# Conformer layer step on 8 cores: eleven convolution taps moved behind the key runs, the last attention turns written out, and extra matmuls in the waits

## The diff under test

The first product is preceded by 20 unread matmuls in place of 10. VectorE applies 52 taps in place of 63 before the runs; between the first runs three follow each of the first three, in place of each of the first four, and in the turns three follow in place of two, until all 84 are done. The low part of run 3 is packed before run 4 is evacuated. ScalarE reports each half of a packed run, and the small copies for the sample move behind the report of the low part. The ten groups of products are added every four taps in place of every five. Turns 12 to 16 (and the sample among them) are written out in an order of their own on three engines: the shares of the last pair of heads go to a buffer of their own (`pT_last`), the weighing of pair 2 is cut in two parts, that of pair 3 goes on both sides of the sample's turn, four unread matmuls stand before the score of turn 12 and four before that of turn 14, and the negation of the last two cast units goes from GpSimd to VectorE.

```diff
@@ -76,7 +76,7 @@
...
-WARM = 10
+WARM, FILL = 20, 4
...
@@ -97,17 +97,17 @@
...
 V_TAPS += [(c, t) for t in range(2, TAPS - GROUPS) for c in range(FT)]
-GROUP_AT = {12 + 5 * g: g for g in range(GROUPS)}
+GROUP_AT = {12 + 4 * g: g for g in range(GROUPS)}
 DVE_TAPS = len(V_TAPS)
-TAPS_U, TAPS_RUN = 5, 63
-RUN_TAPS, TURN_TAPS = 3, 2
-LN_SUM, LN_MEAN, LN_VAR = 7, 9, 12
+TAPS_U, TAPS_RUN = 5, 52
+RUN_TAPS, TURN_TAPS = 3, 3
+LN_SUM, LN_MEAN = 7, 9
 X_BANK = 5
...
 NEGATE_AT = {0: W_QK + 6, 1: W_QK + 7, 4: W_OUT, 5: W_OUT + 1, 8: W_OUT + 2}
-POOL_NEGATES = W_OUT + 3
+DVE_NEGATES = W_OUT + 3
 HIGHS_X1 = [(W_OUT + a, W_OUT + b) for a, b in ((5, 5), (5, 6), (6, 7), (7, 8), (8, 9), (9, 10), (10, 11), (11, 12))]
...
@@ -191,6 +191,7 @@
...
         sx = place(at, "sx", [P, P])
+        pT_last = place(at, "pT_last", [P, 2, 6, OWN])
@@ -265,6 +266,9 @@
...
+        def turned_shares(n):
+            return pT_last if n == FT - 1 else pT
         def bias(h):
...
@@ -283,7 +287,7 @@
...
         lo_landed = [sem(f"lo_landed{i}") for i in range(SLOTS)]
-        negated, negated_pool = sem("negated"), sem("negated_pool")
+        negated, negated_dve = sem("negated"), sem("negated_dve")
         hi_done = sem("hi_done")
...
@@ -314,6 +318,7 @@
...
         keys_done, run_evac, run_hi, run_lo = sem("keys_done"), sem("run_evac"), sem("run_hi"), sem("run_lo")
+        x_packed = sem("x_packed")
         scored, shifted, exped, normed = sem("scored"), sem("shifted"), sem("exped"), sem("normed")
...
@@ -482,13 +487,10 @@
...
-                if n < POOL_NEGATES:
+                if n < DVE_NEGATES:
                     pool.wait_ge(negated, n + 1 - CAST_FROM)
                 else:
-                    pool.wait_ge(hi_landed[n % SLOTS], 16 * cast_count(n))
-                    pool.tensor_scalar(w_lo[:, n % SLOTS, :], w_hi[:, n % SLOTS, :].bitcast(F32), -1.0, None,
-                                       ALU.mult).then_inc(negated_pool, 1)
-                    pool.wait_ge(negated_pool, n + 1 - POOL_NEGATES)
+                    pool.wait_ge(negated_dve, n + 1 - DVE_NEGATES)
                 pool.dma_start(w_lo[:, n % SLOTS, :], w_units[n],
...
@@ -648,7 +650,7 @@
...
-                pe.wait_ge(run_lo, RUNS)
+                pe.wait_ge(x_packed, 2 * FT)
                 for n in range(FT):
...
@@ -666,19 +668,21 @@
...
-            def weigh(n):
-                pe.wait_ge(t_copied, TURN_OF[4 * n + 3] + 1)
-                if n:
-                    pe.wait_ge(out_lo, n)
-                for j in (1, 2, 3, 4, 0, 5):
+            def weigh(n, parts=(1, 2, 3, 4, 0, 5)):
+                if parts[0] == 1:
+                    pe.wait_ge(t_copied, TURN_OF[4 * n + 3] + 1)
+                    if n:
+                        pe.wait_ge(out_lo, n)
+                for j in parts:
                     q0, q1 = {0: (0, P), 5: (P, OWN)}.get(j, (0, OWN))
...
                         c = (2 * n + e) * HD
-                        last = pe.matmul(o_psum[half(e), q0:q1], v[:, j, c:c + HD], pT[:, e, j, q0:q1],
-                                         start=j == 1, stop=j == 5)
-                last.then_inc(pv_done, 1)
+                        last = pe.matmul(o_psum[half(e), q0:q1], v[:, j, c:c + HD],
+                                         turned_shares(n)[:, e, j, q0:q1], start=j == 1, stop=j == 5)
+                if parts[-1] == 5:
+                    last.then_inc(pv_done, 1)
...
@@ -731,7 +735,7 @@
...
             score(0)
-            for t in range(NTURN):
+            for t in range(THREE):
                 if t + AHEAD < RUNS:
...
@@ -739,25 +743,40 @@
...
                     column_mean(bank(7)[:, 0:W], ones_c, ssum[:, 0:W]).then_inc(ln_mean, 1)
-                if t <= THREE:
-                    score(t + 1)
-                if THREE <= t < NTURN - 2:
-                    score(t + 2)
+                score(t + 1)
                 if t and pv_pair(t - 1) is not None:
                     weigh(pv_pair(t - 1))
-                if t == NTURN - 1:
-                    weigh_sample()
                 turn(t)
-                if t == LN_VAR:
-                    for k in range(FT):
-                        pe.wait_ge(ln_squared, k + 1)
-                        last = pe.matmul(bank(7)[:, 0:W], ones_c[:, :], ln_squares(k), start=k == 0, stop=k == FT - 1)
-                    last.then_inc(ln_var, 1)
+            def fill(n):
+                for i in range(n):
+                    pe.matmul(bank(6)[:, 0:P], ones_d[:, :], ident[:, :], start=True, stop=True)
+            pe.wait_ge(out_lo, 2)
+            fill(FILL)
+            score(12)
+            score(13)
+            turn(11)
+            fill(FILL)
+            score(14)
+            turn(12)
+            weigh(2, (1, 2, 3))
+            score(SAMPLE_TURN)
+            turn(13)
+            weigh(2, (4, 0, 5))
+            score(16)
+            turn(14)
+            for k in range(FT):
+                pe.wait_ge(ln_squared, k + 1)
+                last = pe.matmul(bank(7)[:, 0:W], ones_c[:, :], ln_squares(k), start=k == 0, stop=k == FT - 1)
+            last.then_inc(ln_var, 1)
+            turn(SAMPLE_TURN)
+            turn(16)
+            weigh_sample()
+            weigh(3, (1, 2, 3))
             turn_sample()
-            weigh(FT - 1)
+            weigh(3, (4, 0, 5))
             for j in (0, 1, 3, 4, 2):
...
@@ -980,7 +999,7 @@
...
                         last = act.activation(kp[half(e), n % 2, e, c0:c1], kT[half(e), n % 2, c0:c1], ACT.Copy)
-                last.then_inc(run_hi, 1)
+                    last.then_inc(run_hi, 1)
...
@@ -998,10 +1017,10 @@
...
                 n, e = divmod(h, 2)
-                if n and e == 0 and p == 0:
+                if 0 < n < FT - 1 and e == 0 and p == 0:
                     act.wait_ge(pv_done, n)
-                act.activation(pT[:, e, p:p + 5, p * P:(p + 1) * P], src[:, 0:BAND].rearrange("p (j n) -> p j n", j=5),
+                act.activation(turned_shares(n)[:, e, p:p + 5, p * P:(p + 1) * P], src[:, 0:BAND].rearrange("p (j n) -> p j n", j=5),
                                ACT.Copy).then_inc(t_copied, 1)
...
@@ -1022,28 +1041,38 @@
...
             pack_high(AHEAD - 1)
-            for t in range(NTURN):
+            for t in range(THREE):
                 if t + AHEAD < RUNS:
                     pack_high(t + AHEAD)
-                if t + 1 < NTURN:
-                    exponential(t + 1)
+                exponential(t + 1)
                 copy_turned(t)
-                if t + 2 == NTURN:
-                    act.preload_act_table_set(SILU)
-                    act.wait_ge(px_done, 1)
-                    act.activation(sx[:, :], bank(7)[:, 0:P], ACT.Copy).then_inc(px_copied, 1)
                 if t >= 2 and pv_pair(t - 2) is not None:
...
                     negate(NEGATE_AT[t])
-                if t in (LN_MEAN + 1, LN_MEAN + 2):
-                    for k in range(2 * (t - LN_MEAN - 1), 2 * (t - LN_MEAN)):
-                        ln_square(k)
-                if t == LN_VAR + 1:
-                    act.wait_ge(ln_var, 1)
-                    act.activation(ssum[:, 0:W], bank(7)[:, 0:W], ACT.Ln, bias=LN_EPS).then_inc(ln_log, 1)
-                    act.wait_ge(ln_log, 1)
-                    act.activation(ssum[:, 0:W], ssum[:, 0:W], ACT.Exp, scale=-0.5).then_inc(ln_root, 1)
+                if t == LN_MEAN:
+                    ln_square(0)
+                    ln_square(1)
+            for t in (11, 12):
+                exponential(t + 1)
+                copy_turned(t)
+            exponential(14)
+            ln_square(2)
+            ln_square(3)
+            copy_turned(13)
+            exponential(SAMPLE_TURN)
+            take_high(2)
+            copy_turned(14)
+            exponential(16)
+            act.wait_ge(ln_var, 1)
+            act.activation(ssum[:, 0:W], bank(7)[:, 0:W], ACT.Ln, bias=LN_EPS).then_inc(ln_log, 1)
+            act.wait_ge(ln_log, 1)
+            act.activation(ssum[:, 0:W], ssum[:, 0:W], ACT.Exp, scale=-0.5).then_inc(ln_root, 1)
+            copy_turned(SAMPLE_TURN)
+            copy_turned(16)
+            act.preload_act_table_set(SILU)
+            act.wait_ge(px_done, 1)
+            act.activation(sx[:, :], bank(7)[:, 0:P], ACT.Copy).then_inc(px_copied, 1)
             act.wait_ge(px_turned, 1)
...
@@ -1264,21 +1293,24 @@
...
                 n, i, c0, c1, _ = run_of(r)
-                dve.wait_ge(run_hi, r + 1)
                 for e in range(2):
+                    dve.wait_ge(run_hi, 2 * r + e + 1)
                     if i == 0:
-                        r0 = 2 * OWN_S * n + OWN_S * e
-                        dve.tensor_copy(qx[half(e), n, r0:r0 + OWN_S], qT[half(e), OWN:W])
                         last = dve.tensor_tensor(q_lo[half(e), n % 2, e, :], qT[half(e), 0:OWN],
...
                     else:
-                        if i == 3 and e == 0:
-                            dve.tensor_copy(kx[:, n, :], kT[:, n % 2, HALO + OWN:NT])
```

(55 more changed lines are left out.)

## What the kernel has to compute

```python
def trunk_layer(x, kv_past, conv_past, g_mix, w_in, rel_table, w_dw, b_dw, ln_g, ln_b,
                w_out, g_ffn, w_gate, w_up, w_down):
    z = rmsnorm(x, g_mix) @ w_in
    q, k, v, u = jnp.split(z, [ATTN_WIDTH, 2 * ATTN_WIDTH, 3 * ATTN_WIDTH], axis=-1)
    if kv_past is None:
        o_attn = band_attention_prompt(q, k, v, rel_table)    # own chunk of 64 and 8 before it
    else:
        o_attn, new_k, new_v = band_attention_sample(q, k, v, kv_past[0], kv_past[1], rel_table)
    # GLU, causal depthwise convolution of 31 taps, LayerNorm, silu
    o_conv, new_conv = conformer_conv(u, conv_past, w_dw, b_dw, ln_g, ln_b)
    x = x + jnp.concatenate([o_attn, o_conv], axis=-1) @ w_out
    h = rmsnorm(x, g_ffn)
    x = x + (jax.nn.silu(h @ w_gate) * (h @ w_up)) @ w_down
```

## The kernel as it stood

| | before |
|---|---|
| time, median of 3 | 408.14 us (407.49 to 409.45) |
| time of the profiled execution | 408.82 us |
| its span on the slowest core (5) | 407.0 us; cores 401.3 to 407.0 us |
| TensorE busy | 379.7 us (93%) |
| VectorE busy | 248.2 us (61%) |
| ScalarE busy | 222.6 us (55%) |
| GpSimd busy | 112.5 us (28%) |
| HBM | 75.43 MB moved, mean 185 GB/s |
| chain that ended last | TensorE 68%, DMA 13%, VectorE 9%, ScalarE 4%, issue 4% |

### Its profile

How to read it: one execution, slowest core, us unless ns; L and a number is a source line. 1 busy time by engine, 2 the same in 40 slices (tenths; PEclk the granted TensorE clock), 3 DMA queues, 4 the chain that set the end, 5 groups by cost and what they waited for, 6 DMA issues and landing times.

```text
span 407.0 us, 7147 instructions; the slowest of 8 cores (401.3 to 407.0 us)
## 1 busy us (share of the span) xinstructions
PE 379.7 (93%) x2872; PEld 360.1 (88%) x2872; DVE 248.2 (61%) x472; ACT 222.6 (55%) x380; POOL 112.5 (28%) x77
## 2 busy tenths in 40 slices
PE   5799999997999996979998999999999999999992
PEld 4799877796999995659998999999999999999991
DVE  0839898999686758433775986445443554553532
ACT  3676477755566756362765555455454546454431
POOL 1000021120220113400004553444345424444422
PEclk9599999999799999889999999999999999999998
DMA  7999999674888699600946556555555565566612
GB/s 205 327 310 283 274 142 143 174 162 112 192 203 231 153 300 300 112 2 3 278 134 206 181 183 184 180 194 174 199 166 196 166 201 200 186 194 201 206 50 105
DMA packets 22984, 75.43 MB, mean 185 GB/s; under 512 B 3556, under 2 KB 4196, under 8 KB 22824
## 3 DMA queue, kind: packets, MB, share of 16 engines
q1 hardware_dynamic: 18056, 58.45, 45.9%
q0 software_dynamic: 4320, 15.73, 18.2%
q10 hardware_dynamic: 576, 0.80, 0.7%
HBM read 72.77 MB, written 2.45 MB: 185 GB/s over the span
## 4 chain that ended last, share of the span: by engine, by line
PE 68%; DMA 13%; DVE 9%; ACT 4%; issue 4%; POOL 1%; POOLq 0%; ACTq 0%; DVEq 0%
PE s_psum L534 9%; PE s_psum L529 9%; PE s_psum L530 9%; PE a_psum L530 6%; PE a_psum L529 6%; DMA w_hi<-w_units 6%; PE a_psum L534 6%; DVE y L1171 4%; DMA comb<-band_bias 3%; DMA w_raw<-w_units 3%; PE r_psum L529 3%; PE r_psum L530 3%; PE r_psum L534 3%; DVE y L1193 2%; PE o_psum L530 2%
## 5 line engine op out<-in xcount | busy, mean ns | idle before, releaser
L470 POOL TENSOR_TENSOR w_lo<-w_raw,w_hi 128x1024 fp32r<-128x1024 f32 x32 | 80.3, 2509 | 142.6 <-ACT w_hi L839 142.6
L839 ACT ACTIVATE w_hi<-w_raw 128x1024 fp32r<-128x1024 f32 x80 | 84.4, 1056 | 26.6 <-DMA w_raw<-w_units 26.3
L1124 DVE TENSOR_TENSOR w_lo<-w_raw,w_hi 128x1024 fp32r<-128x1024 f32 x49 | 61.1, 1249 | 36.4 <-ACT w_hi L839 30.8
L529 PE MATMUL s_psum<-f_hi,w_hi 128*128 128x260 f32 x168 | 41.6, 284 | 0.8 <-ACT w_hi L839 0.8
L530 PE MATMUL s_psum<-f_lo,w_hi 128*128 128x260 f32 x168 | 41.3, 283 | 0.0
L1171 DVE SCALAR_TENSOR_TENSOR y<-u,cst,y 128x256 f32<-128x256 f32 x80 | 33.6, 480 | 0.7
L529 PEld LDWEIGHTS s_psum<-f_hi,w_hi 128*128 128x128 f32 x168 | 31.5, 188 | 1.0 <-issue 1.0
L492 POOL DMA_DIRECT2D w_lo<-w_units x15 | 13.8, 917 | 66.0 <-ACT w_lo L844 65.4
L530 PEld LDWEIGHTS s_psum<-f_lo,w_hi 128*128 128x128 f32 x168 | 31.7, 189 | 0.0
L481 POOL DMA_DIRECT2D w_hi<-w_units x15 | 10.7, 714 | 67.9 <-PE a_psum L534 58.8
L1090 ACT ACTIVATE p_hi<-tmp 128x260 fp32r<-128x260 f32 x22 | 9.3, 422 | 35.7 <-DVE tmp L1426 35.7
(11 more groups left out here) (312 smaller groups left out, 1080.5 us busy)
## 6 DMA issues: line engine op xcount, KB each, us to landing
w_raw<-w_units SPq DMA_DIRECT2D x80, 512.0 KB, 3.7
w_hi<-w_units POOLq DMA_DIRECT2D x15, 512.0 KB, 8.6
w_lo<-w_units POOLq DMA_DIRECT2D x15, 512.0 KB, 7.7
comb<-band_bias SPq DMA_DIRECT2D x8, 640.0 KB, 10.1
xh<-x_h SPq DMA_DIRECT2D x4, 482.0 KB, 7.9
xt_own<-x_t SPq DMA_DIRECT2D x3, 512.0 KB, 12.7
xt_halo<-x_t SPq DMA_DIRECT2D x1, 1536.0 KB, 11.1
xu<-x_u SPq DMA_DIRECT2D x4, 318.0 KB, 7.6
```

The source lines that it names most:

```text
L470: pool.tensor_tensor(w_lo[:, n % SLOTS, :], w_raw[:, n % SLOTS, :], w_hi[:, n % SLOTS, :].bitcast(F32), ALU.subtract).then_inc(lo_done["po ...
L529: pe.matmul(out, wh, hi(k), start=start and k == kts[0], stop=False)
L839: act.activation(w_hi[:, n % SLOTS, :], w_raw[:, n % SLOTS, :], ACT.Copy).then_inc(hi_done, 1)
L1124: dve.tensor_tensor(w_lo[:, n % SLOTS, :], w_raw[:, n % SLOTS, :], w_hi[:, n % SLOTS, :].bitcast(F32), ALU.subtract).then_inc(lo_done["dve ...
```

## On the chip

Faster: a run takes 1.4% less time than it did.

| | before | after |
|---|---|---|
| time, medians side by side | 408.79 us (407.49 to 410.61) | 403.68 us (400.62 to 404.68) |
| ratio, 95% interval | | 0.9862 (0.9823 to 0.9901) |
| time of the profiled execution | 408.82 us | 403.38 us |
| spans of the cores, mean | 404.8 us | 397.2 us |
| span of the slowest core | 407.0 us (core 5) | 401.5 us (core 4) |

The account below looks back on a forecast made before the run. TensorE, or what feeds it, was taken to set the end of four stretches. The terms 3.9 + 2.3 - 1 + 0.7 + 3 - 1 = 7.9 us less gave 400.2 us, range 396.5 to 404.5.

Parts of the forecast that it names:

- the first half: Before the first score and in the turns: fewer early taps, a tap more per turn, new packing; counted at 5.2 us.
- the last turns: From the bias landing to the output projection: 23.0 us would become about 20 us when written out, 3 us less.
- the bias of head 6: Last head's bias load: starts as much earlier as its scores, but follows more taps and delays the cache; minus 1 us.
- the wait and the low clock before the first score: At the first scores: TensorE's 3.95 us wait goes, 3.9 us, and half speed behind it ends, 2.3 us.
- the third tap: In each turn: one more tap of 0.42 us where vector was almost full; 1 us taken off the gain.
- TensorE is full behind the first scores: Behind the four touched stretches: TensorE has no idle time, so the summed 7.9 us reaches the end.
- The first weights: First product: twenty unread matmuls may hold the clock up, but idle before the third pair remains; 0.7 us gained.
- The other side: Turns and last turns: extra tap bounds every turn, late bias holds the end back; 410.5 us, slower by over 0.5% 0.03.

## Looking back

### Why the prediction was right in the sum and wrong in its terms

The prediction was 400.2 us with a range of 396.5 to 404.5; the kernel took 403.68 us, inside the range and 3.5 us above the forecast. The forecast was a sum of 7.9 us less. With one half of the change alone on the chip at a time, the gain turns out to have come from other terms than those it was made of: the first half (fewer taps before the runs, a third tap in each turn, the new packing order), counted at 5.2 us, gave nothing alone, and the last turns, counted at 3 us, gave more. That the time still fell inside the range is in part luck: the two errors have opposite signs.

**The main cause of the gain is the rewritten last turns** (their order, the buffer of their own for the last shares, and the two negations on VectorE). Alone, with no unread matmul added, they took the kernel to a ratio of 0.9899 (0.9846 to 0.9951), 4.1 us of 410.87. The way from the shift of turn 12, VectorE's first instruction that reads the bias of head 6, to the output projection fell from 22.3 us in the mean of the cores to 17.7 us. Two kernels on one chip that both have the first half and differ in the last turns alone say the same: 410.92 with the old ones and 406.10 us with the new ones, with 22.9 and 18.6 us for that way. I had counted 3 us for this stage, from core 5 alone; it gave 4.6 us without the unread matmuls. Part of it can be read off: the transposition of turn 12 began 6.3 us after that shift before (means over the cores) and 3.1 us after. In the kernel before, the whole weighing of pair 2 stood ahead of it; in the kernel after, the weighing stands behind it, in halves. A second part is in the normalisations. With a negation of 2.78 us on GpSimd under way, one took 1.22 us in the kernel before, where one without it took 0.55 us (core 5 before):

```profile
157.93 0.55 DVE L1310 TENSOR_SCALAR probs<-probs,stats 128x640 f32<-128x640 f32 x1
...
159.66 2.78 POOL L489 TENSOR_SCALAR w_lo<-w_hi 128x1024 fp32r<-128x1024 f32 x1 [3.81 <-DMA w_hi<-w_units]
...
161.57 1.22 DVE L1310 TENSOR_SCALAR kT<-kT,stats 128x640 f32<-128x640 f32 x1
```

In the kernel after, with the negations on VectorE at 0.69 us, it took 0.56 us:

```profile
160.48 0.56 DVE L1342 TENSOR_SCALAR kT<-kT,stats 128x640 f32<-128x640 f32 x1
...
160.95 0.69 DVE L1386 TENSOR_SCALAR w_lo<-w_hi 128x1024 fp32r<-128x1024 f32 x1
```

(core 4 after). How the 4.6 us divide between the order, the shares buffer and the negations was not tried.

**The unread matmuls in the last turns seem to carry about 1.6 us, which the forecast did not count by itself.** Without these two groups of four the kernel took 403.61 us, with them 401.97 us on the same chip, ratios to before 0.9873 and 0.9829 with overlapping intervals, so the size is not certain. On a core where TensorE waited 3.69 us for the score of turn 14 without them, the clock fell, and the half weighing took 2.47 us in place of 1.52; on two others, with waits of 3.06 and 3.01 us, it stayed at 1.00. With them it stayed at 1.00 on all eight cores between 150 and 170 us. They are no guarantee: in the first profile of the kernel after, the core whose bias came last waited 3.53 us with them in place, and had 0.91 over that stretch.

**The step that failed: the wait and the low clock before the first score, 5.2 us of the 7.9.** I took the 3.95 us wait and the 2.3 us of low clock from core 5, took off 1 us for the third tap, and let the rest reach the end. Both disappeared: the first score moved from 101.4 to 98.1 us in the mean of the cores and no low clock followed it. The first error is in size. Core 5 was the worst core: six others waited 2.7 to 2.8 us and one 3.5, and on three cores the clock did not fall at all. The larger error is in the path. I had written that TensorE is full behind the first scores, so that the gain reaches the end. The first half alone, with the last turns as before, had a ratio of 0.9995 (0.9966 to 1.0023): its 2.9 us at the first score were gone by turn 12, whose shift came 0.2 us later than in the kernel before. With the new last turns and no unread matmuls added, the kernel had the ratio 0.9898 with the first half and 0.9899 without it.

The gain was lost at two places. Compare, on one chip, the two kernels with the new last turns and no unread matmuls added, one with the first half and one without. VectorE's shift of turn 0 came 4.0 us earlier with the first half, that of turn 3 4.1 us, that of turn 4 2.4 us, that of turn 11 2.1 us, and that of turn 12 0.1 us later (means over the cores).

The second place is the bias of head 6, and it took all that was left. In the first half alone it was issued at 144.65 us on core 0, and VectorE had it at 160.59, 2.85 us after it had run out of other work. The transfers were the bound, at a DMA share of 0.99 over 144 to 161 us: 2 MB of caches ahead of it on its queue, and weights on GpSimd's. I had priced this at minus 1 us and written that the bias would start as much earlier as its scores. It did not: in the mean of the cores the kernel after has its first score 3.4 us earlier and this load 1.3 us earlier (142.0 against 143.3 us). In the two kernels of one chip above it was issued 1.3 us earlier with the first half (142.9 against 144.2 us) and took 14.9 in place of 13.4 us. That its landing was the bound is shown by moving that load ahead of the caches. On the same chip, the kernel with the whole change and this move had the shift of turn 12 at 155.6 us and no wait for the bias on any core; the kernel with the change but without the move and the added unread matmuls had it at 158.0, with a wait of 2.9 us in the mean. With the load moved in both, the first half brought that shift from 156.3 to 154.6 us; without the move, the two kernels that differ by the first half alone had it at 158.0 and 157.9 us. These two pairs ran on different chips. The Trainium skill, "DMA: Bandwidth & Descriptors", section "Issuing engines are not separate DMA queues", says that transfers started by different engines run on the same 16 DMA engines and interleave. This case agrees: on core 4 of the kernel after the bias, on Sync's queue, took 15.49 us while weights were loading from GpSimd's, with a DMA share of 1.01 over these 15.5 us.

The first place lies between the shifts of turns 3 and 4. There every chain of waits in the kernel after names a weight load on GpSimd's queue, 12.3 to 13.3 us long on the eight cores. On core 4 it was issued at 100.12 us and landed after 13.31 us, with ScalarE 3.20 us idle for it at 113.45 us and TensorE 1.32 us before a score. In the mean of the cores it was issued 2.0 us earlier than in the kernel before (99.7 against 101.7 us), but took 12.8 in place of 10.6 us, and ScalarE stood 2.7 us idle where it had not stood at all. The two other pairs with and without the first half show the same: 13.1 against 9.9 us and 12.6 against 10.4, with 2.9 and 2.5 us idle against none and 0.1. The negations that free this load stand behind the packing of the runs, so they did not move up as far as the scores. That this load is the cause is read from the traces; no run moved it. The third tap, for which I had taken off 1 us, does not show as a cost in every turn: from turn 5 to turn 11 the kernel after keeps a lead of 2.0 to 2.2 us over the kernel before, with 1.4 in turn 9 alone.

Once the bias was moved, about half of the 1.7 us was lost again in the old last turns before the projection (0.8 us left), with a granted clock of 0.65 and 0.71 on core 0, where the kernel before with the same move had 1.00. The first half with the early bias had the ratio 0.9942 against 0.9979 without the first half, with overlapping intervals. How much the first half adds inside the whole change on a chip where transfers are quicker stays open; it is between nothing and about 1.5 us in what was run.

**The first weights: 0.7 us forecast, about nothing found.** The 20 unread matmuls were to hold the clock up ahead of the first product. They end at 7.8 us, two pairs of that product follow at 9.05, TensorE then stands 3.08 us for its third pair, and the clock is 0.50 again when that begins (core 4 after):

```profile
12.95 0.61 PE L531 MATMUL s_psum<-a_hi,w_hi 128*128 128x318 f32 x1 [3.08 <-ACT a_hi L877]
...
16.27 2.31 PE L536 MATMUL s_psum<-a_hi,w_lo 128*128 128x318 f32 x8
```

The eight low-part matmuls take 2.31 us there and 1.32 in the next unit. The first matmuls that spread the roots of the norms over the partitions came at 25.1 us in the mean of the cores, against 25.3 before.

**The mean core was not the metric.** In the profiled execution the mean span fell by 7.6 us, close to the 7.9 that I forecast; the slowest core's fell by 5.5. The slowest core was the one whose bias landed last: its shift 12 came at 158.46 us, the other seven's at 153.2 to 156.5, and it alone had a low clock in the last turns. When the same kernel ran on another chip, the shift 12 of all eight lay between 153.3 and 156.9 us, and the ratio was 0.9829. The Trainium skill, "HBM Reference", section "Specifications (TRN2)", says that the two cores of a pair share their memory's bandwidth. No run here tells whether that or something else spreads the landings. Shown is that the first use of the bias spread over 5.2 us in one execution, with the load issued between 140.8 and 142.8 us and landing 12.2 to 15.5 us later.

**The other side.** The way in which I had the kernel come out slower was a third tap that binds every turn and a late bias. The late bias was real and took what was left of the first half's gain by turn 12 in the run that had it alone. It did not make the kernel slower: it took no more than the first half had given, and the new last turns gained on top of that. That the third tap bound every turn does not show.

### What to carry to other kernels

In this kernel an earlier start of a stage was worth no more than the next thing that it had to meet. Before a gain at one place is added to the sum, follow the chain from there to the next transfer that is bound by bandwidth, and ask whether that transfer moves too. Read the wait on all cores and not on the slowest one alone, and expect the time from the core whose transfer lands last. When two halves of a change are each plausible, run each half alone: here that settled more than the reading of the whole had.

### What was not expected of the hardware

- The same wait did not always cost the clock. Before the first score, core 0 of the kernel before waited 2.71 us and had a granted clock of 1.00 over 95 to 110 us; core 2 waited 2.73 us and had 0.89; core 5 waited 3.95 us and had 0.77:

```profile
101.07 0.41 PE L642 MATMUL s_psum<-kp,q_hi 128*128 128x384 f32 x1 [2.71 <-DVE kp L1279]
95.00:110.00 15.00, 11.74 (x93) 1.00 0.63 139
...
101.17 0.42 PE L642 MATMUL s_psum<-kp,q_hi 128*128 128x384 f32 x1 [2.73 <-DVE kp L1279]
95.00:110.00 15.00, 12.27 (x89) 0.89 0.61 136
```

(cores 0 and 2, timeline and stretch.)

- More unread matmuls at the start did not bring a higher clock at the first weights. In the four profiles with 20 of them the granted clock over 14 to 16 us was at most 0.66 on all 32 cores; in the six with 10 it was 1.00 on 18 of 48.
- A negation of 128 x 1024 took 0.69 us on VectorE, 1.05 us on ScalarE and 2.78 us on GpSimd, where it also slowed a VectorE normalisation from 0.55 to 1.22 us.
- The bias of 640 KB took 12.2 to 15.5 us to land on the six cores of the kernel after whose chain of waits it ends, and the core that got it last set the kernel's time.
